# A decoder trunk with experts: who sends for the up half of a right slot

### What is the reference?

```python
def swiglu(h, w_g, w_u, w_d):
    return (jax.nn.silu(h @ w_g) * (h @ w_u)) @ w_d

def moe_swiglu(h, w_r, b_r, w_g, w_u, w_d):
    ...
    top_v, top_i = lax.top_k(logits, TOP_K)
    top_w = jax.nn.softmax(top_v, axis=-1)
    ...
    for e in range(N_EXPERTS):
        out = out + gates[:, e:e + 1] * swiglu(t, w_g[e], w_u[e], w_d[e])
```

### What was edited?

SP sends for gate's half of a right slot alone; POOL sends for up's half on its own queue. Each of the eight right slots has a semaphore of its own for the up half, and ScalarE waits for both halves. POOL's program sends for the first four up halves (j = 8 to 11) at the start of a pass, and for the other four (j = 12 to 15) behind the gather of the next pass's rows; each has a small POOL instruction (pass_step) ahead of it.

```diff
-    PASS_PARTS = [1] * KT + [2] * KT + [1] * DSLOT
+    PASS_PARTS = [1] * PASS_FILLS
...
+        up_filled = [sem(f"up_filled{k}") for k in range(KT)]
...
-                        for m in range(2):
-                            sp.dma_start(dst[:, m:m + 1, :], gu_rows[m][:, bass.ds(e * KT + j - KT, 1), LEFT:DFF]
-                                         ).then_inc(slot_filled[slot], 16)
+                        sp.dma_start(dst[:, 0:1, :], gu_rows[0][:, bass.ds(e * KT + j - KT, 1), LEFT:DFF]).then_inc(slot_filled[slot], 16)
...
+            def right_up(p, e, *slots):
+                for j in slots:
+                    slot = pass_slot(j)
+                    dst = ring[:, slot, RIGHT:2 * RIGHT].rearrange("p (m c) -> p m c", m=1)
+                    pool.wait_ge(low_ready, p * PASS_FILLS + (NSPLIT + j - NSLOT + 1))
+                    pass_step(p * STEPS + (12 + j - KT + (0 if j < KT + 4 else 2)))
+                    pool.dma_start(dst, up_rows[:, bass.ds(e * KT + j - KT, 1), LEFT:DFF]).then_inc(up_filled[j - KT], 16)
+
             def expert_pass(p):
+                right_up(p, p % NE, *range(KT, KT + 4))
                 pool.wait_ge(*lfull("uA2", p))
-                pass_step(p * 3 + 4)
+                pass_step(p * STEPS + 16)
                 pool.dma_start(id_in[:], ids_of[bass.ds(p * PASS_CAP + PASS_CAP, PASS_CAP), :]).then_inc(ids_loaded, 16)
                 pool.dma_start(id_out[:], ids_of[bass.ds(p * PASS_CAP, PASS_CAP), :]).then_inc(ids_loaded, 16)
                 pool.wait_ge(ids_loaded, p * 32 + 32)
-                pass_step(p * 3 + 5)
+                pass_step(p * STEPS + 17)
                 nc.gpsimd.indirect_dma_start(xe, None, token_rows, bass.IndirectOffsetOnAxis(ap=id_in[:, 0:1], axis=0),
                                              bounds_check=S - 1, oob_is_err=False).then_inc(xe_loaded, 16)
+                right_up(p, p % NE, *range(KT + 4, 2 * KT))
                 for i in range(2):
                     pool.wait_ge(*ltaken(f"d{i}", p))
...
+            right_up(rounds * NE - 1, NE - 1, *range(KT, KT + 4))
+            pass_step((rounds * NE - 1) * STEPS + 16)
+            pass_step((rounds * NE - 1) * STEPS + 17)
+            right_up(rounds * NE - 1, NE - 1, *range(KT + 4, 2 * KT))
...
             def high_in_pass(j, p):
                 slot = pass_slot(j)
                 act.wait_ge(slot_filled[slot], pass_filled(j, p))
+                if KT <= j < 2 * KT:
+                    act.wait_ge(up_filled[j - KT], p * 16 + 16)
                 act.wait_ge(highs_used, p * PASS_FILLS + (NSPLIT + j - 2))
```

More of the change, by code:

```diff
@@ L795, in pass_step @@
                 nc.gpsimd.tensor_tensor(zeros[0:1, 1:2], zeros[0:1, 2:3], zeros[0:1, 3:4], ALU.add).then_inc(pass_stepped, 1)
-            nc.gpsimd.memset(zeros[0:1, 1:2], 0.0).then_inc(pass_stepped, 4)
+            STEPS = 11
+            nc.gpsimd.memset(zeros[0:1, 1:2], 0.0).then_inc(pass_stepped, STEPS + 1)
+            up_rows = we_up[0].rearrange("e (k p) c -> p (e k) c", p=P)
+            def right_up(p, e, *slots):
[5 more added lines that the diff above has]
+                    pool.dma_start(dst, up_rows[:, bass.ds(e * KT + j - KT, 1), LEFT:DFF]).then_inc(up_filled[j - KT], 16)
             def expert_pass(p):
+                right_up(p, p % NE, *range(KT, KT + 4))
                 pool.wait_ge(*lfull("uA2", p))
-                pass_step(p * 3 + 4)
+                pass_step(p * STEPS + 16)
                 pool.dma_start(id_in[:], ids_of[bass.ds(p * PASS_CAP + PASS_CAP, PASS_CAP), :]).then_inc(ids_loaded, 16)
@@ L804, in expert_pass @@
                 pool.wait_ge(ids_loaded, p * 32 + 32)
-                pass_step(p * 3 + 5)
+                pass_step(p * STEPS + 17)
                 nc.gpsimd.indirect_dma_start(xe, None, token_rows, bass.IndirectOffsetOnAxis(ap=id_in[:, 0:1], axis=0),
                                              bounds_check=S - 1, oob_is_err=False).then_inc(xe_loaded, 16)
+                right_up(p, p % NE, *range(KT + 4, 2 * KT))
                 for i in range(2):
                     pool.wait_ge(*ltaken(f"d{i}", p))
-                pass_step(p * 3 + 6)
+                pass_step(p * STEPS + 22)
                 nc.gpsimd.indirect_dma_start(result_rows, bass.IndirectOffsetOnAxis(ap=id_out[:, 1:2], axis=0), yexp, None,
@@ L819, in _ @@
             pool.wait_ge(psum_full[b], lcount("ga1", rounds * NE - 1) + (1 - in_pass.uses[b]))
-            pass_step((rounds * NE - 1) * 3 + 4)
+            right_up(rounds * NE - 1, NE - 1, *range(KT, KT + 4))
+            pass_step((rounds * NE - 1) * STEPS + 16)
+            pass_step((rounds * NE - 1) * STEPS + 17)
+            right_up(rounds * NE - 1, NE - 1, *range(KT + 4, 2 * KT))
             for t in range(TT):
@@ L823, in _ @@
                     pool.wait_ge(low_ready, (rounds * NE - 1) * PASS_FILLS + (NSPLIT + (18, 19, 20, 20)[2 * t + c]))
-                    pass_step((rounds * NE - 1) * 3 + 5 + 2 * t + c)
+                    pass_step((rounds * NE - 1) * STEPS + 22 + 2 * t + c)
                     pool.dma_start(rows_got[t][c], result_rows[c * S + t * P:c * S + t * P + P, :]).then_inc(rows_back[2 * t + c], 16)
```

### What did one profiled run look like?

The page is one execution under the profiler, slowest core; times in us unless marked ns, Lnnn a source line. Parts: engine busy times, 40 slices in busy tenths (PEclk is TensorE's granted clock), DMA queues, the critical chain, the costliest instruction groups (busy, mean ns, idle before and its releaser), DMA issues.

```text
span 1312.5 us, 17692 instructions
## 1 busy us (share of the span) xinstructions
PE 1297.3 (99%) x6542; PEld 1086.0 (83%) x6542; DVE 1010.5 (77%) x804; ACT 830.2 (63%) x748; POOL 144.1 (11%) x153
## 2 busy tenths in 40 slices
PE   8999999999999999999999999999999999999998
PEld 7988878888889888788878888888888888888786
DVE  7567765444466677688888888888889889888988
ACT  5555564444455555576777767777678677777774
POOL 4201010000012010110020110210200200200103
PEclk9999999999999999999999999999999999999999
DMA  9623426555576335299999999999999999999996
GB/s 341 208 98 128 161 97 194 193 191 192 193 250 199 103 128 185 85 344 363 354 398 367 373 387 377 365 379 388 370 367 381 395 368 364 411 361 370 397 360 244
DMA packets 113914, 374.98 MB, mean 286 GB/s; under 512 B 10642, under 2 KB 31294, under 8 KB 113868
## 3 DMA queue, kind: packets, MB, share of 16 engines
q1 hardware_dynamic: 106348, 365.09, 74.7%
q0 software_dynamic: 3008, 7.00, 1.5%
q10 hardware_dynamic: 4512, 2.26, 0.6%
HBM read 368.96 MB, written 7.13 MB: 287 GB/s over the span
## 4 chain that ended last, share of the span: by engine, by line
PE 78%; DVE 10%; DMA 6%; ACT 3%; issue 3%; POOL 0%; SPq 0%; DVEq 0%; ACTq 0%
PE bank L1789 33%; PE bank L1785 21%; PE bank L1786 21%; DVE wl L1251 4%; DVE wl L1237 2%; DMA ring<-in_we_gate 2%; DMA ring<-in_we_up 2%; ACT wh L870 1%; PE bank L2461 1%; DMA ring<-in_we_down 1%; DMA ring<-in_w_in 1%; ACT wh_third L870 1%; DVE scratch L1401 1%; DVE scratch L1379 1%; DVE aT_low L1256 1%
## 5 line engine op out<-in xcount | busy, mean ns | idle before, releaser
L1251 DVE TENSOR_TENSOR wl<-ring,wh 128x3072 fp32r<-128x3072 f32 (+1 forms) x127 | 402.2, 3186 | 50.7 <-PE bank L1789 27.0
L870 ACT ACTIVATE wh<-ring 128x3072 fp32r<-128x3072 f32 (+1 forms) x127 | 335.8, 2644 | 128.2 <-DMA ring<-in_we_up 40.7
L1237 DVE TENSOR_TENSOR wl<-ring,wh 128x2048 fp32r<-128x2048 f32 (+3 forms) x77 | 182.9, 2375 | 120.4 <-ACT wh L856 120.3
L1785 PE MATMUL bank<-wh,xh 128*128 128x512 f32 x608 | 238.6, 392 | 3.5 <-DVE wl L1251 3.5
L1789 PE MATMUL bank<-wl,xh 128*128 128x512 f32 x880 | 237.8, 389 | 0.0
L1786 PE MATMUL bank<-wh,xl 128*128 128x512 f32 x608 | 236.8, 389 | 0.0
L856 ACT ACTIVATE wh<-ring 128x2048 fp32r<-128x2048 f32 (+3 forms) x77 | 152.8, 1984 | 111.6 <-PE bank L1786 100.6
L1251 DVE TENSOR_TENSOR wl<-ring,wh_third 128x3072 fp32r<-128x3072 f32 (+1 forms) x64 | 184.9, 2889 | 20.5 <-PE bank L1789 9.6
L1789 PEld LDWEIGHTS bank<-wl,xh 128*128 128x128 f32 x880 | 165.2, 188 | 34.5
L870 ACT ACTIVATE wh_third<-ring 128x3072 fp32r<-128x3072 f32 (+1 forms) x64 | 153.7, 2401 | 28.4 <-DMA ring<-in_we_up 22.6
L1785 PEld LDWEIGHTS bank<-wh,xh 128*128 128x128 f32 x608 | 114.2, 188 | 29.8 <-issue 6.0
(11 more groups left out here) (290 smaller groups left out, 1699.6 us busy)
## 6 DMA issues: line engine op xcount, KB each, us to landing
ring<-in_we_down SPq DMA_DIRECT2D x56, 1536.0 KB, 8.8
ring<-in_we_gate SPq DMA_DIRECT2D x32, 1536.0 KB, 6.9
ring<-in_we_up SPq DMA_DIRECT2D x32, 1536.0 KB, 9.0
ring<-in_we_gate SPq DMA_DIRECT2D x64, 640.0 KB, 5.1
ring<-in_we_up SPq DMA_DIRECT2D x64, 640.0 KB, 6.7
ring<-in_w_in SPq DMA_DIRECT2D x8, 1536.0 KB, 7.1
ring<-in_w_gate SPq DMA_DIRECT2D x10, 1024.0 KB, 5.1
ring<-in_w_up SPq DMA_DIRECT2D x10, 1024.0 KB, 5.1
```

Of the source, the lines that this page charges most:

```text
L870: nc.scalar.activation(wh_in_pass(j, n), ring[:, slot, 0:n], ACT.Copy).then_inc(high_ready, 1)
L1237: nc.vector.tensor_tensor(wl[:, j, 0:n], ring[:, slot, 0:n], wh[:, j, 0:n].bitcast(F32), ALU.subtract).then_inc(low_ready, 1)
L1251: nc.vector.tensor_tensor(wl[:, j % 2, 0:n], ring[:, pass_slot(j), 0:n], wh_in_pass(j, n).bitcast(F32), ALU.subtract).then_inc(low_ready, 1)
L1785: nc.tensor.matmul(dst, x_high, w_high, start=first, stop=False)
```

### What were the times without the change?

| | before |
|---|---|
| time, median of 3 (lowest to highest) | 1311.74 us (1310.15 to 1314.27) |
| profiled execution: its time, its span | 1314.49 us, 1312.5 us |
| PE, DVE, ACT, POOL busy | 99%, 77%, 63%, 11% of the span |
| DMA queue of the hardware (SP's) | 365.09 MB, 74.7% of 16 engines' span |
| DMA queue of the software (POOL's) | 7.00 MB, 1.5% |
| 700 to 800 us: PE busy, DMA share, GB/s | 100.00 us, 0.98, 378 |
| chain that ended last, by engine | PE 78%, DVE 10%, DMA 6%, ACT 3%, issue 3% |

### What did the forecast say?

The prediction took TensorE to set the time in the expert passes, without slack. Seven passes with a 6 us stall made 42 us, less about 2 us for the parallel queue: 1352 us, range 1332 to 1380.

### What happened to the run time?

Change in run time: +2.6%.

The kernel took 1347.39 us (median of 6 runs, 1341.71 to 1354.64) against 1314.38 us for the kernel before (6 runs): a ratio of 1.0257, 95% interval 1.0233 to 1.0280, so 33 us slower. The profiled execution of after has a span of 1347.4 us.

A forecast was written before the change was run, and what follows sets the result against it.

The forecast's parts named there:

- The direction: For the whole kernel: slower 90%, faster 5%, within 0.3% 5%.
- the mechanism: At a pass's fifth right slot, POOL sends the up half behind id lists, their wait and the gather, so TensorE stalls.
- the wait that the prediction counted: At the fifth right slot, TensorE waits for ScalarE's high part of the late up half; about 6 us a pass.
- TensorE sets the time in the passes, and a stall isn't won back: In the expert passes, TensorE waits only 3.5 us for VectorE between 600 and 1250 us and has no slack.
- The first four halves fall due while POOL is free: For the first four right slots, POOL's request leaves about a microsecond behind SP's.
- The 2 us that the prediction took off for a parallel queue: Over the whole kernel, the parallel queue saves about 2 us, taken off the 42 us of stalls.
- The fifth half is sent 14 us late: At the fifth right slot (j = 12), POOL sends at about 886.5 us, where SP sends at 872.52.
- It lands 5 us after issue: The fifth up half, 640 KB, lands about 5 us after issue, at 891.5 us, against a median of 6.3 us.
- The stall is about 6 us a pass: At the fifth right slot: about 4.5 us in an ordinary pass, plus a microsecond or two for steps and gather.
- The way to the other side: POOL's queue lands late halves in about 2 us, the stall vanishes: about 1306 us; faster got 5%.

### Why was the prediction right, and where it was off?

The prediction said 1352 us, 40 us more than before, by a stall of about 6 us a pass at the fifth right slot; measured were 1347.39 us, 33 us more. The main cause of the loss is that the up half of the fifth right slot of a pass arrives too late for TensorE, because POOL sends for it behind the id loads, the wait for them and the gather. In the kernel before, with SP's queue alone, holding back the up halves of the fifth to seventh right slots, so that the fifth was copied about 1 us later than in the change, made 1355.03 us, some 5 us of it by a lower clock (an estimate from the passes with and without it); sending for only the last four from POOL made 1348.94 us, the whole loss; sending for only the first four from POOL made 1318.04 us. The direction and the mechanism were right. That the size came out so close is in part luck: the wait that the prediction counted came to 1.9 us a pass where it had forecast about 6 us, and a second wait, which it left out, added 1.6 us.

- *TensorE sets the time in the passes, and a stall isn't won back.* Right. In seven passes the five right slots and the down slot after the third hidden transpose grew by 29 us in all, and the rest of the passes by 0.2 us.
- *The first four halves fall due while POOL is free.* Right in the main: alone they cost 4 us, and beside the late half nothing that shows (1348.94 us without them on POOL's queue, 1347.39 us with them). The 2 us that the prediction took off for a parallel queue weren't seen in any run.
- *The fifth half is sent 14 us late.* Too much. In the pass of the kernel before that the prediction read, SP had sent it 0.8 us before POOL saw the left columns done (872.52 against 873.31 us); in the change it left 7.5 us after that point, so it was about 8 us late. Counted from the end of the low part that frees its slot, it left after 0.6 us before and after 9.3 us in the mean of the change's seven passes. The prediction's pass was the slow one: its gather issue took 3.17 us, where it took 1.0 us in the other six passes of the kernel before and 1.02 us in the change. For the id wait the prediction took a mean of 4.7 us; in the change it was 2.7 us.
- *It lands 5 us after issue.* Too little: from sending to ScalarE's copy, the fifth half took 5.0 to 7.1 us in the seven passes, 6.4 us in the median. In the kernel before, with this half held back on SP's queue, it took 4.6 us in one pass when sent 6.2 us after the left columns, and 4.0 to 4.1 us in seven passes when sent 11.3 us after them. So about 2 us of the copy's delay may belong to POOL's queue, or to the gather that stands ahead of the half in it, and not to the late send; neither was tried by itself.
- *The stall is about 6 us a pass.* The passes grew by 4.1 us in the mean, so this term was half again too large. TensorE's wait for ScalarE's copy, the wait that was forecast, was 13.3 us in seven passes, 1.9 us each: the request went out much less late than forecast, and the slower landing made up for only a part of that. What the prediction left out was a second wait: VectorE's low part follows ScalarE's copy, and TensorE waits for it before the slot's last block, 1.6 us in every one of the seven passes. In one of them VectorE had first stood 6.08 us waiting for the small copy of the hidden block, which ScalarE makes after the large one.
- *The way to the other side, that POOL's queue lands late halves in about 2 us.* It didn't: in no kernel that sends halves from POOL was their median under 6.7 us.

Sending for all eight halves ahead of the ids was no full cure: 1328.40 us, 14 us more than before. The gather then fell on the transfers of down's rows; with the ids and gather alone put there in the kernel before, the time was 1321.24 us, so that is about half of the 14 us. What makes the other half isn't shown.

### What carries over to other kernels?

An engine that sends for transfers does so in the order of its program, so a request put behind another job's wait inherits that wait (here it left 9.3 us after its slot was free, where it had left after 0.6 us): count from the event that makes it due to the instruction ahead of it, and then to the landing, and compare that with when the data is used. Slack hides a delay only until it is used up: copied 10.7 us after the left columns (in one pass of each kernel) the late half cost 6 us in all, and at 14.6 us, 3.9 us later, it cost 33 us over seven passes. And a job moved out of the way lands on something else, so look for its cost in the next stage too.

### What did the runs show of the hardware?

A POOL instruction of one element (two inputs in SBUF) took 0.18 us when VectorE made no low part and up to 6.26 us when it did (in the run with the ids loaded early); in the change one ran from 893.46 to 895.32 us, while VectorE's two low parts ran from 889.71 to 895.26 us. The gather's issue took 1.0 us where it met no low part; begun during one, it took 2.99 to 3.43 us and ended 0.9 us after that part each time. Plain DMA issues on POOL took 0.52 to 0.64 us throughout. The Trainium skill, SBUF — State Buffer, section "Who interferes with whom", says that a VectorE instruction with two SBUF inputs contends with a GpSimd instruction that reads SBUF; the low part has two SBUF inputs, and the traces agree (0.18 against 5.97 us, with the fifth half ahead of the ids). Such steps made the sends hard to time: in one pass, loading the ids early won 3.8 us at the wait and 0.3 us at the send.

With the first four halves on POOL's queue and the last four on SP's, the two kinds of 640 KB halves landed in 6.7 and 6.8 us in the median, though they stand at different places of a pass. The Trainium skill, DMA: Bandwidth & Descriptors, section "Latency and other measured facts", puts the first byte of a transfer on the software queue (here POOL's) at about 1 us and of one on the hardware queue (here SP's) at about 0.6 us. No run here shows the first byte by itself, and the two medians show no such difference.

TensorE's granted clock fell from 2.4 to 1.2 GHz around twelve stalls of 1.9 to 9.5 us in the right slots, in the profiled executions of four kernels: with the ids loaded early, with only the last four halves on POOL's queue, with the fifth half sent ahead of the ids, and with SP holding halves back longer. It fell during the stall or within 1.6 us behind it, and stayed low for 3.4 to 10.2 us, with matmuls 0.427 us apart instead of 0.227. Stalls alone don't tell when it falls: in the change's profiled execution, with seven waits for ScalarE's copy of up to 2.5 us, it stayed at 2.4 GHz through all the passes.
